# An index beyond the bound for the empty places of an expert block

### What is the reference?

```
g_top, g_idx = lax.top_k(grp_prob, 1)              # one of 4 groups
in_grp = take_along_axis(e_logits, g_idx)          # its 8 experts
e_top, e_idx = lax.top_k(in_grp, TOP_K)            # TOP_K = 2
e_w = softmax(e_top) * g_top
hg  = silu(x @ w_gate[e]) * (x @ w_up[e])          # 32 experts, 1024 -> 256
out += (hg * e_w) @ w_down[e]                      # 256 -> 1024
y = rmsnorm(x + out, g_final)
```

### What does the change do?

The index of an empty place is now beyond the bound, for gathers as for scatters, and every indirect transfer of token rows gets a bound and leaves out rows beyond it. For the gathers VectorE adds the large index of empty places to the table before it is scaled, in the first blocks and in the further ones.

```diff
--- before.py
+++ after.py
@@ -1789,7 +1789,7 @@
         first_in = early[:, 0:2 * NT * 2 * NE].rearrange("p (i a n) -> p i a n", a=2, n=NE)
         off, in_more = rs(2 * NT, NMORE), rs(2 * NT, NMORE)
         more_in = early[:, 0:2 * NT * 2 * NMORE].rearrange("p (i a n) -> p i a n", a=2, n=NMORE)
-        over_f, pair_f = rs(NBLK), rs(NBLK)
+        over_f, pair_f, token_f = rs(NBLK), rs(NBLK), rs(NBLK)
         lgT = attn[0:36, 5504:5504 + NT * P]
         assert at_r[0] <= 5120, at_r
         at_u = [5120]
@@ -1807,9 +1807,9 @@
         r_act = steps("route_act", "lgp lgs ge ee")
         r_dve = steps("route_dve",
                       "A0 lg gmax gs ge4 gsum gtop gq gq2 gidx msk0 msk1 ml m1 d1 q1 q1b i1 oh1 ml2 m2 d2 q2 q2b i2 oh2 "
-                      "A fi dm w0 w1a w1 w2 cnt dsel sel ap token e0 pf pair "
+                      "A fi dm w0 w1a w1 w2 cnt dsel sel ap e0 tf token pf pair "
                       "capq nmore one ends cmp more min tab cmp2 nr tabn starts base do osel low os slot off im0 im off2 place "
-                      "mi token2 e2 pf2 pair2")
+                      "mi e2 tf2 token2 pf2 pair2")
         s_route = sem("route_weights_loaded")
         s_bias = sem("group_bias_loaded")
 
@@ -1957,10 +1957,12 @@
             tt(at_place, places, sel.unsqueeze(2).to_broadcast([P, 2 * NT, 2 * CAP]), ALU.is_equal).then_inc(r_dve.step("ap"), 1)
             dve.wait_ge(r_pe["first"], r_pe.after(0, "first"))
             table = bank[5][:, 0:2 * NE].rearrange("p (a n) -> p a n", a=2)
-            ts(token_all[:, 0:NE], table[:, 1, :], 2.0, C("half"), ALU.mult, ALU.add).then_inc(r_dve.step("token"), 1)
             n0, n1 = slice(0, NE), slice(NE, NBLK)
             stt(over_f[:, n0], table[:, 0, :], 0.0, C("empty")[:, n0], ALU.is_equal, ALU.mult).then_inc(r_dve.step("e0"), 1)
             dve.wait_ge(r_dve["e0"], r_dve.after(0, "e0"))
+            tt(token_f[:, n0], table[:, 1, :], over_f[:, n0], ALU.add).then_inc(r_dve.step("tf"), 1)
+            dve.wait_ge(r_dve["tf"], r_dve.after(0, "tf"))
+            ts(token_all[:, n0], token_f[:, n0], 2.0, C("half"), ALU.mult, ALU.add).then_inc(r_dve.step("token"), 1)
             stt(pair_f[:, n0], table[:, 0, :], -1.0, over_f[:, n0], ALU.add, ALU.add).then_inc(r_dve.step("pf"), 1)
             dve.wait_ge(r_dve["pf"], r_dve.after(0, "pf"))
             ts(pair_all[:, n0], pair_f[:, n0], 2.0, C("half"), ALU.mult, ALU.add).then_inc(r_dve.step("pair"), 1)
@@ -2026,9 +2028,11 @@
             n1 = slice(NE, NBLK)
             dve.wait_ge(r_pe["more"], r_pe.after(0, "more"))
             table = bank[7][:, 0:2 * NMORE].rearrange("p (a n) -> p a n", a=2)
-            ts(token_all[:, n1], table[:, 1, :], 2.0, C("half"), ALU.mult, ALU.add).then_inc(r_dve.step("token2"), 1)
             stt(over_f[:, n1], table[:, 0, :], 0.0, C("empty")[:, n1], ALU.is_equal, ALU.mult).then_inc(r_dve.step("e2"), 1)
             dve.wait_ge(r_dve["e2"], r_dve.after(0, "e2"))
+            nc.vector.tensor_tensor(token_f[:, n1], table[:, 1, :], over_f[:, n1], ALU.add).then_inc(r_dve.step("tf2"), 1)
+            dve.wait_ge(r_dve["tf2"], r_dve.after(0, "tf2"))
+            ts(token_all[:, n1], token_f[:, n1], 2.0, C("half"), ALU.mult, ALU.add).then_inc(r_dve.step("token2"), 1)
             stt(pair_f[:, n1], table[:, 0, :], -1.0, over_f[:, n1], ALU.add, ALU.add).then_inc(r_dve.step("pf2"), 1)
             dve.wait_ge(r_dve["pf2"], r_dve.after(0, "pf2"))
             ts(pair_all[:, n1], pair_f[:, n1], 2.0, C("half"), ALU.mult, ALU.add).then_inc(r_dve.step("pair2"), 1)
@@ -2113,7 +2117,8 @@
         def moe_pool(pool):
 
             def gather(j, b):
-                pool.indirect_dma_start(xg[b], None, a["h_rows"], bass.IndirectOffsetOnAxis(token_all[:, j:j + 1], 0)).then_inc(s_xg[b], 16)
+                pool.indirect_dma_start(xg[b], None, a["h_rows"], bass.IndirectOffsetOnAxis(token_all[:, j:j + 1], 0),
+                                        bounds_check=2 * NT * P - 1, oob_is_err=False).then_inc(s_xg[b], 16)
 
             pool.wait_ge(r_dve["token"], r_dve.after(0, "token"))
             for j in range(4):
@@ -2127,18 +2132,21 @@
                 if j == 0:
                     pool.wait_ge(r_dve["pair"], r_dve.after(0, "pair"))
                 pool.wait_ge(e_dve["y"], e_dve.after(j, "y"))
-                pool.indirect_dma_start(a["pair_rows"], bass.IndirectOffsetOnAxis(pair_all[:, j:j + 1], 0), yb[j % 2], None).then_inc(s_rows[j % 2], 16)
+                pool.indirect_dma_start(a["pair_rows"], bass.IndirectOffsetOnAxis(pair_all[:, j:j + 1], 0), yb[j % 2], None,
+                                        bounds_check=2 * NPAIR - 1, oob_is_err=False).then_inc(s_rows[j % 2], 16)
             n = rounds(pool)
             with pool.Fori(0, n) as i:
                 for k in range(2):
                     j = pool.snap(2 * i + (NE + k))
                     pool.wait_ge(e_dve["ix"], e_dve.after(pool.snap(2 * i + k), "ix"))
                     pool.sem_inc(s_go, 1)
-                    pool.indirect_dma_start(xg[k], None, a["h_rows"], bass.IndirectOffsetOnAxis(token_col[k], 0)).then_inc(s_xg[k], 16)
+                    pool.indirect_dma_start(xg[k], None, a["h_rows"], bass.IndirectOffsetOnAxis(token_col[k], 0),
+                                        bounds_check=2 * NT * P - 1, oob_is_err=False).then_inc(s_xg[k], 16)
                     pool.wait_ge(e_dve["y"], e_dve.after(j, "y"))
                     pool.wait_ge(e_dve["pc"], e_dve.after(pool.snap(2 * i + (k + 1)), "pc"))
                     pool.sem_inc(s_go, 1)
-                    pool.indirect_dma_start(a["pair_rows"], bass.IndirectOffsetOnAxis(pair_col[k], 0), yb[k], None).then_inc(s_rows[k], 16)
+                    pool.indirect_dma_start(a["pair_rows"], bass.IndirectOffsetOnAxis(pair_col[k], 0), yb[k], None,
+                                        bounds_check=2 * NPAIR - 1, oob_is_err=False).then_inc(s_rows[k], 16)
 
         def moe_pe(pe):
 
```

### Where does the old version spend its time?

One profiled execution on the slowest core, in us unless ns is written; L12 is line 12 of the kernel. 1 busy time (PEld: TensorE's weight loads), 2 busy tenths in 40 slices (PEclk: granted clock), 3 DMA queues, 4 the chain that ended last, 5 costly groups with the idle time before them and its releaser, 6 DMA issues.

```text
span 1341.9 us, 15255 instructions
## 1 busy us (share of the span) xinstructions
PE 1122.7 (84%) x6014; PEld 679.4 (51%) x6014; DVE 429.5 (32%) x900; ACT 278.4 (21%) x577; POOL 209.1 (16%) x226
## 2 busy tenths in 40 slices
PE   5999999996878778999799988699758887877770
PEld 3544555543767666666354558344434444444430
DVE  2001233333664756434431013133643111111115
ACT  2000366634331323210200002122101111101101
POOL 1000355501010100100200000000612222222214
PEclk9999999997998989999899998799968999889985
DMA  8211013102113221500745200653376999999966
GB/s 262 64 63 62 3 63 141 63 0 68 63 64 102 69 80 63 157 0 0 236 164 173 99 0 1 251 188 126 140 315 218 418 416 416 416 416 416 416 243 243
DMA packets 86202, 224.71 MB, mean 167 GB/s; under 512 B 19147, under 2 KB 28235, under 8 KB 77310
## 3 DMA queue, kind: packets, MB, share of 16 engines
q1 hardware_dynamic: 78340, 197.49, 39.4%
q0 software_dynamic: 7760, 26.22, 5.0%
q10 hardware_dynamic: 42, 0.17, 0.1%
HBM read 202.46 MB, written 21.40 MB: 167 GB/s over the span
## 4 chain that ended last, share of the span: by engine, by line
PE 54%; issue 17%; DMA 16%; DVE 7%; POOL 2%; SPq 2%; ACT 2%; DVEq 0%; POOLq 0%; ACTq 0%
PE bank L416 17%; PE bank L412 15%; DMA sb_act_a<-w_up 14%; PE bank L2158 4%; PE bank L1075 3%; PE bank L2173 2%; PE bank L1615 1%; PE bank L1685 1%; SPq L2092 1%; DMA sb_W<-cache_mem_v 1%; DVE sb_scr L337 1%; PE bank L722 1%; PE bank L1080 1%; PE bank L742 1%; PE bank L1827 1%
## 5 line engine op out<-in xcount | busy, mean ns | idle before, releaser
L416 PE MATMUL bank<-sb_W,sb_act_a 128*128 128x512 f32 x480 | 219.0, 603 | 1.7 <-issue 1.0
L412 PE MATMUL bank<-sb_act_a,sb_W 128*128 128x512 f32 (+1 forms) x768 | 213.1, 435 | 1.3 <-DVE sb_act_a L344 1.3
L412 PEld LDWEIGHTS bank<-sb_act_a,sb_W 128*128 128x128 f32 x768 | 115.9, 191 | 92.8 <-issue 90.8
L416 PEld LDWEIGHTS bank<-sb_W,sb_act_a 128*128 128x128 f32 x480 | 88.8, 193 | 101.3 <-issue 99.6
L2158 PE MATMUL bank<-sb_W,sb_act_b 128*64 128x256 f32 x512 | 69.0, 430 | 27.3 <-DMA sb_W<-w_up 23.6
L1075 PE MATMUL bank<-sb_x 128*128 128x128 f32 x512 | 68.3, 284 | 9.7 <-DVE sb_x L1464 6.2
L1075 PEld LDWEIGHTS bank<-sb_x 128*128 128x128 f32 x512 | 61.9, 195 | 16.3 <-DVE sb_x L1464 6.5
L2158 PEld LDWEIGHTS bank<-sb_W,sb_act_b 128*64 128x64 f32 x512 | 45.5, 155 | 46.5 <-issue 34.7
L2228 DVE TENSOR_TENSOR sb_act_b<-bank,sb_act_b 128x128 f32<-128x128 f32 x34 | 9.9, 292 | 181.6 <-ACT sb_act_b L2209 181.6
L2130 POOL DMA_INDIRECT pair_rows<-sb_act_b,sb_attn x32 | 31.6, 987 | 210.7 <-DVE sb_act_b L2240 210.7
L2209 ACT ACTIVATE sb_act_b<-bank 128x128 f32<-128x128 f32 x34 | 9.4, 278 | 246.9 <-PE bank L2158 246.9
(11 more groups left out here) (401 smaller groups left out, 1591.3 us busy)
## 6 DMA issues: line engine op xcount, KB each, us to landing
sb_W<-w_gate SPq DMA_DIRECT2D x16, 1024.0 KB, 23.3
sb_W<-w_up SPq DMA_DIRECT2D x16, 1024.0 KB, 25.6
sb_W<-w_down SPq DMA_DIRECT2D x16, 1024.0 KB, 21.4
sb_W<-w_in SPq DMA_DIRECT2D x7, 2048.0 KB, 8.5
sb_conv<-w_gate SPq DMA_DIRECT2D x9, 1024.0 KB, 23.3
sb_conv<-w_up SPq DMA_DIRECT2D x9, 1024.0 KB, 26.1
sb_gz<-w_down SPq DMA_DIRECT2D x9, 1024.0 KB, 22.6
sb_act_a<-w_gate SPq DMA_DIRECT2D x9, 1024.0 KB, 24.1
```

Source lines behind the costliest of these rows:

```text
L412: mm = nc.tensor.matmul(out[:, 0:cols.stop - cols.start], slot(unit)[:, c, m * P:(m + 1) * P], src[:, c, cols], start=c == 0, stop=c == KC ...
L416: mm = nc.tensor.matmul(out[:, :], src[:, c, ja * P:(ja + 1) * P], w, start=c == 0, stop=c == KC - 1)
```

### How fast was the old version?

| | before |
| --- | --- |
| median of 3 runs | 1346.47 us (1344.55 to 1349.22) |
| the profiled execution | 1343.79 us, span 1341.9 us |
| PE busy | 1122.7 us (84%) |
| DVE busy | 429.5 us (32%) |
| POOL busy | 209.1 us (16%) |
| moved by DMA | 224.71 MB in 86202 packets |
| hardware queue of SyncE (q1) | 39.4% of the 16 engines' span |
| software queue of GpSimd (q0) | 5.0% of the 16 engines' span |

### What was expected?

The prediction took the DMA engines to bound the expert blocks: about 10 us back there, up to 1 us lost at the start and a slightly shorter last scatter sum to -9 to -10 us, so 1337 us, range 1327 to 1346.5 us.

### Did it help?

New time over old: 0.9899, so faster.

The changed kernel takes 1333.38 us (median of 4 runs, 1332.41 to 1335.68) against 1347.70 us (median of 4, 1344.55 to 1349.22). The ratio is 0.9899, with a 95% interval of 0.9876 to 0.9923: 13.6 us less (0.0101 x 1347.7), between 10.4 and 16.7.

The account below looks back on a forecast made before the run.

Parts of the forecast that it names:

- What bounds the kernel: Expert blocks, 1042 to 1294 us: DMA engines busy all the time at 415 GB/s, TensorE working 143 of 180 us.
- A left-out row costs nothing: Gathers and scatters in the expert blocks: assumed that the 896 empty places of 2176, once left out, cost nothing.
- The slower end: Whole kernel about 1350 us: left-out rows still cost descriptors, GpSimd's issues and the start lengthen; slower by over 0.3%: 0.07.
- The even share of the saving: Expert blocks: the saving falls evenly on the 16 engines, making the stretch 15 us shorter.
- The sum's upper case: Expert blocks: 0.41 of the 37 us of gathers and scatters comes back, 15 us, if the relief is even.
- How much of it comes back: Expert blocks: between 3 to 9 us with uneven relief and 15 us with even relief; 10 us taken.
- the uneven case: Expert blocks: an engine carries neighbouring places, those with the first are hardly relieved; perhaps 3 to 9 us comes back.
- The start: Ahead of the first gathers: two dependent small operations more, about 0.3 to 0.5 us each, up to 1 us.
- GpSimd's issues: Indirect transfers: the bound makes GpSimd's issues longer, part of the strongest way to an end at about 1350 us.
- The total: Whole kernel: about -9 to -10 us, so 1337 us; faster by over 0.3% given chance 0.74.

### Why the prediction came out right, and where a term was mis-sized

The main cause of the measured gain: the expert blocks are bound by the 16 DMA engines, and an empty place now costs them next to nothing. The pieces of two left-out half rows go by in 9 ns instead of 166 ns, 7.85 MB less are moved, and the stretch in which TensorE waits for weights, from the first gate and up matmul of block 8 to that of block 31 (of 34, counted from 0), got 8.2 us shorter of 203.9 us. How much of the relief comes back is set in the main by the engine that has the fewest empty places: with the same rows left out but the empty places packed on few engines, the kernel ran at 0.9991 of the time before (0.9979 to 1.0003), and the stretch was only 2.0 us shorter; with the empty places dealt evenly to the engines the stretch was 10.3 us shorter, and the kernel ran at 0.9891 (0.9868 to 0.9915).

The prediction's steps one by one:

- What bounds the kernel. The prediction put it on the DMA engines, and it held: before and after, nearly every wait of TensorE in the blocks ends with a load of up weights, and the weights' share of the engines' time rose from 87.0% to 92.0% as that of gathers and scatters fell from 14.6% to 9.7%.
- A left-out row costs nothing, was the assumption. Nearly so: it stays in the queue, as 4 B of an 8 B packet, at 9 ns instead of 166 ns. The slower end, by which it would cost its engine a full descriptor, did not come about.
- The even share of the saving. The sum's upper case was 41% of 37 us, 15 us. That is for 252 us of the kernel, so 12.1 us for 203.9. Measured, the software queue's time on the mean engine fell by 11.9 us between blocks 8 and 31, and by 11.8 to 12.0 us with the other arrangements of the same empty places, so the sum was of the right size.
- How much of it comes back. The prediction took 3 to 9 us if an engine carries neighbouring places, so that those with the first ones are hardly relieved, 15 us if the relief is even, and 10 us as the middle. The mechanism of the uneven case was the right one, but the engine with the first places is not hardly relieved: it carries four places from the first and four from the second half of each block, and so has 58 empty rows per half, worth 9 us over all blocks, the top of that range. From the first gather to the last block's matmuls the changed kernel took 276.5 us instead of 289.6, 13.0 us less; a second profile of it gives 277.8 us, 11.8 us less. This is the mis-sized term, 10 us forecast. That the forecast came as close is partly luck, for 10 us was the middle of two cases of which neither was worked out engine by engine. Of the 13.0 us, 2.8 lie ahead of block 8 and 2.1 behind block 31, where single profiles scatter, and why they come back was not isolated.
- The start. Up to 1 us was allowed for the two more operations ahead of the token indices; they take 0.20 us each and put the first gather off by 0.5 us.
- GpSimd's issues. With the bound a scatter's issue takes 1.02 us (median) instead of 0.99 us. Ahead of nearly every scatter GpSimd waits some 4 us or more for VectorE, so this is off the path.
- The total. 1337 us was forecast, 1333.38 us measured, within 1327 to 1346.5 us. The profiled spans differ by 10.0 us and the medians by 14.3 us; the spans are of one execution each, and the profiled one before, with 1343.79 us, lay below all four timed ones (1344.55 to 1349.22 us). In the runs made together later the same change measured 0.9916, 11.3 us. The forecast's 9 to 10 us less lies just below the first interval (10.4 to 16.7 us) and inside that of the later runs (8.5 to 14.3 us).

### What carries over to other kernels?

Where the DMA engines are the limit, bytes that nobody needs are worth their time even in a queue with a seventh of the traffic (14.6% of the engines' time); first look whether the stretch's rate is flat at its ceiling. Then ask on which engines the saved bytes lie: a transfer lands with its slowest engine, so a saving that sits on few engines can be worth next to nothing (0.9991 of the time before, for the same bytes that gave 0.9899 here), and dealing the empty places evenly to the groups of partitions costs no instruction. Count the relief per engine from the real distribution of the data, not from its mean.

### What did the hardware show that was not expected?

- A row left out by the bound does not vanish from the queue: the number of packets of the software queue is 7760 before and after, and 1896 of them shrank from 4096 B to 8 B and 48 to 2052 B.
- The indirect transfers hardly land sooner: the median from issue to landing went from 6.9 to 6.8 us for the scatters and from 7.5 to 7.1 us for the gathers, though 41% of their rows in the blocks are left out. The first gather, which had the engines for itself, landed 3.5 us after its issue in both kernels, so the rest of the 7 us is most likely the engines' other traffic, and an indirect transfer's own latency is no measure of what it costs.
- Imbalance between the engines hardly shows in the first part of the stream. With the empty places packed the DMA rate was 414 GB/s from 1100 to 1150 us, 405 from 1150 to 1200 us and 393 from 1200 to 1240 us, in these rows of the table of stretches of that kernel (columns as before):

```profile
1100.00:1150.00 50.00, 42.88 (x270) 24.55 (x266) 6.24 (x17) 5.17 (x12) 11.14 (x11) 0.90 1.02 414
1150.00:1200.00 50.00, 37.74 (x251) 22.07 (x251) 6.75 (x17) 4.31 (x10) 12.18 (x12) 0.93 1.01 405
1200.00:1240.00 40.00, 32.66 (x203) 17.92 (x199) 5.90 (x15) 4.31 (x10) 8.12 (x8) 0.91 1.00 393
```

The changed kernel shows the same later and weaker, and the order with the empty places dealt evenly hardly at all (first the changed kernel, then the even order):

```profile
1240.00:1260.00 20.00, 15.76 (x118) 9.83 (x120) 2.58 (x8) 1.73 (x4) 6.11 (x6) 1.00 0.96 392
```

```profile
1240.00:1260.00 20.00, 16.40 (x118) 9.19 (x114) 2.66 (x7) 2.59 (x6) 4.06 (x4) 1.00 1.02 413
```

In the kernel before it was 417 GB/s. A reading that fits, but that no run isolates, is that the relieved engines run ahead within the four slots of weights and fall short of work only when these are used up. Either way a flat rate early in a stream is no proof of balance.
